# The scan of a hybrid decoder step with channels on the partitions: inputs kept in channel order, two heads in two halves of the output, the state part in the same sum, a minimum in place of the mask

## The chip, the core and the metric

The kernel runs on one core of one Trainium2 chip. The metric is the device time of one execution in microseconds (us). It is written in a language in which each engine's program is its own function, with explicit semaphores: TensorE (PE), VectorE (DVE), ScalarE (ACT), GpSimd (POOL) and SyncE (SP, which only issues transfers). Each engine runs its program in the order in which it is written. A semaphore is waited for with `wait_ge` and raised with `then_inc`.

## The reference, cut to what matters

One layer of a decoder for 512 prompt tokens and 8 sample tokens, all in float32. Of it, the state-space branch is what the change touches. There are 32 heads of 64 channels (2048 channels) in four groups `g`; a group has 8 heads `k`, and B and C of 128 states `n`. The scan goes by chunks of 128 tokens, so 4 chunks x 4 groups = 16 steps:

```
act = silu(conv_b + causal_conv4(xBC));  xs, B, C = split(act)
cs   = cumsum(dt * A)                    # within a chunk, per head
lmat = exp(where(causal, cs[l] - cs[s], -inf))
cb   = einsum('bclgn,bcsgn->bclsg', C, B)
y_diag = einsum('bclsgk,bcsgkp->bclgkp', cb[..., None] * lmat, xs * dt)
state  = state * exp(cs_last) + einsum('bclgn,bclgkp->bcgkpn', B, xs * dt * exp(cs_last - cs))
y_off  = einsum('bclgn,bcgkpn->bclgkp', C, state_before) * exp(cs)
y = (y_diag + y_off + d_skip * xs) * silu(z);  grouped rmsnorm;  projection
```

Beside it stand a pooling branch (`pool_in`), two gates (`gate_ssd`, `gate_pool`), a cross-attention, an MLP, and the same layer for the sample tokens, whose large states are streamed through.

## The kernel before, in words

**Projections.** All large products are tiles of 128 output columns. A float32 operand is split in two parts, and `gemm` (L371) sums three products (`w_hi` x `a_hi`, `w_hi` x `a_lo`, `w_lo` x `a_hi`) over 8 blocks of the depth, for two halves of 260 tokens, into one of two PSUM pairs `slot`. ACT makes `w_hi` (`split_hi`, L349) as soon as the GEMM two tiles earlier is done, DVE makes `w_lo` (`split_lo`, L356). Tiles come in this order: 24 of the convolution's input (`T_XBC`), 16 of z (`T_Z`), 8 of pool_in (`T_PU`), 8 of gate_ssd (`T_GA`), 8 of gate_pool (`T_GB`), and then the rest of the layer.

**Convolution.** For each of 24 tiles `conv_front` copies the product out of PSUM (ACT), does four taps on DVE, a tanh on ACT and the closing multiplication on DVE. Channels stand on the partitions, tokens along the free axis. The first 16 tiles (`xs`) go into `abuf`; behind the next GEMM PE turns each with four 128 x 128 transposes, and ACT copies it to `xs_tok`, with tokens on the partitions. The last 8 tiles stay as they are (`bc`: B and C).

**Scan.** The 16 steps are laid between the tiles of z (steps 1 to 8, two GEMMs a step, in the first step one) and of pool_in (steps 9 to 16, one GEMM a step, cut in two). PE's order in a z step:

```
step_a(c, gr)
if s > 1:
    gemm(pe, T_Z + 8 * c + 2 * gr, a_hi, a_lo)
step_b(c, gr, s)
gemm(pe, T_Z + 8 * c + 2 * gr + 1, a_hi, a_lo)
step_c(s)
```

Four more PSUM banks, `aux` 0 to 3, serve the scan. `step_a` makes the product of C and B (`cb`, bank 1), one transpose of B (bank 3), and rows (bank 0): a product with a bf16 mask of large negative numbers (`maskneg`), to which the cumulative sums of four heads are added. ACT takes exponentials of these rows with a bias per head (`decays`, four of 128 columns for four heads) and copies the turned B (`b_turned`). `step_b` makes the rows of the other four heads, y_off (C times the state, bank 2) and the state product (bank 3). DVE scales `xs_tok` by the time steps (`prep`: `xdt` and `xdd`), masks `cb` (`cbm`), multiplies the decays by it (`weights_a` and the end of `carry`), and in `carry` also scales y_off into `yacc` and updates the state. `step_c` makes the diagonal part, 8 products into bank 2, each with 128 weight columns (a head's weights) and 64 streamed columns (its `xdt`). `finish_y` adds that and the skip term to `yacc` and stores y over `xs_tok`. POOL makes the skip term, one operation a step (`skip_term`). Between them DVE and ACT serve the GEMMs: `z_tile` splits the next weights and makes `zs` (z times its sigmoid) out of PSUM; beside pool_in it is `split_lo` alone.

**After the scan.** PE turns the final state. Beside gate_ssd and gate_pool DVE, POOL and DMA queues work through the sample states: `decay_state` on POOL (n = 0 to 15), `recurrence_s` on DVE (L1200 for the first part, L1207 for the second). In the same loop PE turns y back to channel order, 4 transposes for each of 16 blocks (L1684), and DVE multiplies it by `zs` (L1237, `yt_ev`). From there the square (ACT), sums over pairs (POOL) and products with ones (`y_sums`, PE, between the tiles of gate_pool) lead to the grouped norm. `windows` on POOL makes the pooling branch's means.

## Time and profile before

| | |
|---|---|
| median of 3 runs | 1337.98 us (1337.47 to 1340.96) |
| the profiled execution | 1335.26 us, span 1333.5 us |
| PE, matmul | 1271.6 us busy, 95% of the span |
| DVE | 741.0 us, 56% |
| ACT | 450.8 us, 34% |
| POOL | 150.9 us, 11% |
| TensorE clock granted, mean | 0.979 of full speed |

The shares are means over the whole span, of which the change touches the first part: the convolution, the scan and the two gates. A stage that an engine fills can be gained or lost there microsecond for microsecond. In a stage where no engine is full, the chain of waits sets the time. The profiled execution carries a recorder, and its time stands beside the runs, not among them.

### The profile page before, as it was taken

Reading aid. Unit: us, or ns where it says so; the run is one execution under the profiler, and the core shown is the slowest. Engines: PE = TensorE matmul, PEld = TensorE weight load, DVE = VectorE, ACT = ScalarE, POOL = GpSimd, SP = SyncE. Lnnn points to the kernel's source line nnn. Section 1 sums busy time; section 2 is a strip of 40 time slices with the busy share of each in tenths; the row PEclk is TensorE's granted clock in tenths of the full one; section 3 lists DMA queues with packets and bytes.
Section 4 is the critical chain, followed back from the end, with each engine's and each line's share of the span. In section 5 each row is a group of like instructions: output and inputs, shape, how many; then the busy total and the mean of one; then the engine's idle time right before and its main releaser. Section 6 shows DMA issues by size and latency. Waiting matters only on the chain.

```text
span 1333.5 us, 23877 instructions
## 1 busy us (share of the span) xinstructions
PE 1271.6 (95%) x9801; PEld 1190.7 (89%) x9801; DVE 741.0 (56%) x1485; ACT 450.8 (34%) x752; POOL 150.9 (11%) x176
## 2 busy tenths in 40 slices
PE   6999999999998999799999997999999999999996
PEld 6999989998887888699999995459999999999995
DVE  5777866656778878863444448323543442433433
ACT  4444533333332135532234233223431331322422
POOL 1000002000114976200010000001000000000000
PEclk7999999999999989899999999999999999999998
DMA  6423322222124666242233639502322222323211
GB/s 222 116 68 90 87 73 67 65 64 64 33 80 141 211 189 188 82 140 86 94 127 131 234 111 337 196 4 64 111 95 80 83 92 95 94 94 95 96 64 64
DMA packets 139214, 147.54 MB, mean 111 GB/s; under 512 B 4210, under 2 KB 132386, under 8 KB 138817
## 3 DMA queue, kind: packets, MB, share of 16 engines
q1 hardware_dynamic: 119124, 126.98, 29.9%
q10 hardware_dynamic: 18096, 8.62, 2.3%
q0 software_dynamic: 1904, 10.65, 2.2%
q8 instruction: 68, 1.11, 0.4%
q14 instruction: 22, 0.18, 0.0%
HBM read 130.21 MB, written 16.68 MB: 110 GB/s over the span
## 4 chain that ended last, share of the span: by engine, by line
PE 85%; DVE 7%; ACT 2%; issue 2%; DMA 2%; POOL 1%; SPq 0%; DVEq 0%; ACTq 0%
PE slot L371 68%; PE slot L1863 2%; PE slot L1774 2%; PE aux L1625 2%; PE aux L1618 1%; PE aux L1619 1%; DVE junk L1388 1%; PE aux L1836 1%; ACT w_hi L349 1%; PE slot L1854 1%; DVE sring L1200 1%; DVE w_lo L356 1%; DMA vr<-in_conv_b 1%; DMA w_raw<-in_w_xo 1%; DVE junk_s L1207 1%
## 5 line engine op out<-in xcount | busy, mean ns | idle before, releaser
L356 DVE TENSOR_TENSOR w_lo<-w_raw,w_hi 128x1024 fp32r<-128x1024 f32 x186 | 232.7, 1251 | 350.0 <-ACT w_hi L349 349.8
L349 ACT ACTIVATE w_hi<-w_raw 128x1024 fp32r<-128x1024 f32 x186 | 196.9, 1059 | 563.0 <-PE slot L371 527.2
L371 PE MATMUL slot<-a_hi,w_hi 128*128 128x260 f32 x1408 | 297.3, 293 | 0.7 <-DVE a_lo L1429 0.7
L371 PE MATMUL slot<-a_hi,w_lo 128*128 128x260 f32 x1408 | 285.0, 284 | 0.0
L371 PE MATMUL slot<-a_lo,w_hi 128*128 128x260 f32 x1408 | 284.5, 284 | 0.0
L371 PEld LDWEIGHTS slot<-a_hi,w_hi 128*128 128x128 f32 x1408 | 221.1, 190 | 16.0 <-issue 12.5
L371 PEld LDWEIGHTS slot<-a_lo,w_hi 128*128 128x128 f32 x1408 | 218.6, 190 | 0.0
L371 PEld LDWEIGHTS slot<-a_hi,w_lo 128*128 128x128 f32 x1408 | 218.4, 190 | 0.0
L371 PE MATMUL slot<-b_hi,w_hi 128*128 128x260 f32 x640 | 129.0, 283 | 1.6 <-DVE gate_b L1259 1.6
L371 PE MATMUL slot<-c_hi,w_hi 128*128 128x260 f32 x640 | 129.4, 283 | 0.2 <-DVE c_lo L1341 0.2
L371 PE MATMUL slot<-b_hi,w_lo 128*128 128x260 f32 x640 | 129.0, 283 | 0.0
L371 PE MATMUL slot<-c_hi,w_lo 128*128 128x260 f32 x640 | 129.0, 283 | 0.0
L371 PE MATMUL slot<-b_lo,w_hi 128*128 128x260 f32 x640 | 128.7, 283 | 0.0
L371 PE MATMUL slot<-c_lo,w_hi 128*128 128x260 f32 x640 | 128.7, 283 | 0.0
L371 PEld LDWEIGHTS slot<-b_hi,w_hi 128*128 128x128 f32 x640 | 98.7, 188 | 1.8 <-issue 1.8
L371 PEld LDWEIGHTS slot<-c_hi,w_hi 128*128 128x128 f32 x640 | 98.6, 188 | 0.4 <-DVE c_lo L1341 0.4
L371 PEld LDWEIGHTS slot<-b_hi,w_lo 128*128 128x128 f32 x640 | 98.7, 188 | 0.0
L371 PEld LDWEIGHTS slot<-c_hi,w_lo 128*128 128x128 f32 x640 | 98.6, 188 | 0.0
L371 PEld LDWEIGHTS slot<-c_lo,w_hi 128*128 128x128 f32 x640 | 98.4, 188 | 0.0
L371 PEld LDWEIGHTS slot<-b_lo,w_hi 128*128 128x128 f32 x640 | 98.4, 188 | 0.0
L1445 DVE SCALAR_TENSOR_TENSOR rt<-slot,rstd 128x520 f32<-128x520 f32 x32 | 22.4, 700 | 82.3 <-PE slot L371 82.1
L1052 DVE SCALAR_TENSOR_TENSOR hbuf<-cbuf,cols,hbuf 128x512 f32<-128x512 f32 x72 | 54.1, 752 | 8.4 <-DVE hbuf L1052 1.1
(386 smaller groups left out, 1579.6 us busy)
## 6 DMA issues: line engine op xcount, KB each, us to landing
w_raw<-in_w_in SPq DMA_DIRECT2D x32, 1024.0 KB, 5.8
w_raw<-in_w_up SPq DMA_DIRECT2D x16, 1024.0 KB, 5.3
w_raw<-in_w_down SPq DMA_DIRECT2D x16, 1024.0 KB, 5.1
...
```

The source lines that it names most:

```text
L349: nc.scalar.activation(w_hi[:, t % 2], w_raw[:, t // 2 % 2, :, t % 2 * P:t % 2 * P + P], ACT.Copy).then_inc(hi_ready, 1)
L356: nc.vector.tensor_tensor(w_lo[:, t % 2], w_raw[:, t // 2 % 2, :, t % 2 * P:t % 2 * P + P], w_hi[:, t % 2].bitcast(F32), ALU.subtract).the ...
L371: last = nc.tensor.matmul(slot[t % 2][:, h, 0:HALF], w[:, t % 2, k, :], act[:, k, h * HALF:(h + 1) * HALF], start=(start and k == 0 and n ...
L1052: ins = nc.vector.scalar_tensor_tensor(out=h, in0=b[:, k:k + SEQ], scalar=cols[:, bass.ds(C_CW + CT * k + f, 1)], in1=h, op0=ALU.mult, op1 ...
L1200: ins = nc.vector.scalar_tensor_tensor(out=S, in0=aux[:, 0, gg * P:(gg + 1) * P], scalar=xdt_s[:, tt, b:b + 1], in1=S, op0=ALU.mult, op1=A ...
L1207: ins = nc.vector.tensor_tensor_reduce(junk_s[:, t, :], sring[n % SR][:, t, :], aux[:, 1, gg * P:(gg + 1) * P], 1.0, 0.0, ALU.mult, ALU.ad ...
L1388: ins = nc.vector.tensor_tensor_reduce(junk[:, m, h, :], cache[b % CR][:, m, h * XD:(h + 1) * XD], q_bank(b)[:, h // 2, h % 2 * XD:(h % 2 ...
L1445: nc.vector.scalar_tensor_tensor(out=halves(rt[k % 2][:]), in0=in_slot(t % 2), scalar=0.0, in1=halves(rstd[:]), op0=ALU.max, op1=ALU.mult) ...
L1618: nc.tensor.matmul(aux[:, 2, :], bc[:, GROUPS + gr, c * P:(c + 1) * P], state[:, gr, :], start=True, stop=True)
L1625: last = nc.tensor.matmul(aux[:, 2, j * HD:(j + 1) * HD], decay[:, j, :], xdt[:, j * HD:(j + 1) * HD], start=(j == 0), stop=(j == HPG - 1) ...
L1774: last = nc.tensor.matmul(slot[t % 2][:, 0, 0:MEM], w[:, t % 2, kk, :], u[:, kk, :], start=(kk == 0 and q == 0), stop=(kk == KT - 1 and q ...
L1863: last = nc.tensor.matmul(slot[h // 2][0:NS, 1, h % 2 * XD:(h % 2 + 1) * XD], p_diag[:, m, b, h, :], cache[n % CR][:, m, h * XD:(h + 1) * ...
```

## The change

`xs` stays in channel order, `abuf`, `xs_tok`, the transposes behind the convolution and those of y are gone. In the scan PE turns the part of `xs` that a step needs (bank 1), for `prep`. Both `step_c` operands swap their roles: `xdt` (64 columns) is the weight and the head's decay (128 columns) is streamed, so that y comes out with channels on the partitions, the two heads of a pair in partitions 0 to 63 and 64 to 127. The state part is summed into the same PSUM, as a product of the state with C times the exponential of the cumulative sum (`c_dec`: ACT one 512-column exponential, POOL the multiplication by C, twice a step). In place of the mask DVE takes a minimum (`cs_max`, as a maximum of negated values) ahead of the exponentials. `cb` and the turned B move to bank 2. The skip term is made in place in `xs` by POOL. `finish` adds y and then updates the state. The removed lines are those of the kernel above; left out are renamed semaphores, their counts, and at the start of the kernel four small POOL operations (`maskneg` and `identb`), one DMA of `d_skip` and one small ACT exponential (`ecs`) that go too.

```diff
         x_tok = at("x_tok", [P, NCH, D], R_2)
-        xs_tok = at("xs_tok", [P, NCH, D_INNER], R_2)
+        xs = at("xs", [P, XT_TILES + 1, SEQ], R_2)
...
         decay = at("decay", [P, HPG, P], g)
         xdt = at("xdt", [P, GW], g + 4096)
         xdd = at("xdd", [P, GW], g + 6144)
-        xskip = at("xskip", [P, GW], g + 8192)
-        yacc = at("yacc", [P, GW], g + 10240)
+        c_dec = at("c_dec", [P, HPG, P], g + 8192)
         b_tok = at("b_tok", [P, N_STATE], g + 12288)
...
+
+        def cb_bank():
+            return aux[:, 2, 0:P]
+
+        def bt_bank():
+            return aux[:, 2, P:2 * P]
...
-                pool.wait_ge(x_prep, s)
-                nc.gpsimd.tensor_tensor(
-                    xskip[:].rearrange("p (h d) -> p h d", h=HPG),
-                    xs_tok[:, c, gr * GW:(gr + 1) * GW].rearrange("p (h d) -> p h d", h=HPG),
-                    dskip[:, gr * HPG:(gr + 1) * HPG].unsqueeze(2).to_broadcast([P, HPG, HD]),
-                    ALU.mult).then_inc(skip_ready, 1)
+                pool.wait_ge(cb_ready, s)
+                part = xs[:, 4 * gr:4 * gr + 4, c * P:(c + 1) * P]
+                nc.gpsimd.tensor_tensor(part, part, exp_s[:, 4 * gr:4 * gr + 4, 2 * NS:2 * NS + 1].to_broadcast([P, 4, P]), ALU.mult)
+                for j0 in (0, 4):
+                    pool.wait_ge(cs_exp, 2 * s - 1 + j0 // 4)
+                    ins = nc.gpsimd.tensor_tensor(
+                        c_dec[:, j0:j0 + 4, :], c_dec[:, j0:j0 + 4, :],
+                        bc[:, GROUPS + gr, c * P:(c + 1) * P].unsqueeze(1).to_broadcast([P, 4, P]), ALU.mult)
+                ins.then_inc(skip_ready, 1)
...
-                    act.wait_ge(xtr2_done, t + 1 + i * 8)
-                    nc.scalar.activation(xs_tok[:, :, bass.ds(i * D + t * P, P)],
-                                         aux[:, t % 2, :].rearrange("p (c f) -> p c f", c=NCH),
-                                         ACT.Copy).then_inc(xtr2_evac, 1)
...
             def decays(sem_in, s, c, gr, j0, sem_out):
+
                 act.wait_ge(sem_in, s)
+                nc.scalar.activation(c_dec[:, j0:j0 + 4, :], aux[:, 0, :].rearrange("p (j l) -> p j l", j=4),
+                                     ACT.Exp).then_inc(cs_exp, 1)
+                act.wait_ge(cs_low, 2 * s - 1 + j0 // 4)
                 for j in range(j0, j0 + 4):
-                    last = nc.scalar.activation(decay[:, j, :], aux[:, 0, (j - j0) * P:(j - j0 + 1) * P], ACT.Exp,
+                    last = nc.scalar.activation(decay[:, j, :], decay[:, j, :], ACT.Exp, scale=-1.0,
...
             def b_turned(s):
-                act.wait_ge(cb_ready, s)
-                nc.scalar.activation(b_tok[:], aux[:, 3, 0:P], ACT.Copy)
+                act.wait_ge(bt_ready, 2 * s)
+                nc.scalar.activation(b_tok[:], bt_bank(), ACT.Copy).then_inc(exp_a, 1)
...
                     s = 4 * i + gr + 1
+                    decays(cb_ready, s, i, gr, 0, exp_a)
                     b_turned(s)
-                    decays(cb_ready, s, i, gr, 0, exp_a)
...
                 chain.loop(i, 24)
                 for t in range(8):
-                    conv_front(t + 1, abuf[(t + 1) % 2][:], act_ready, i)
+                    conv_front(t + 1, xs[:, bass.ds(i * 8 + t + 1, 1), :].rearrange("p k n -> p (k n)"), act_ready, i)
                 chain.end(2)
             dve.wait_ge(act_ready, 17)
...
-            def prep(c, gr):
+            def prep(s, c, gr):
                 hd = slice(gr * HPG, (gr + 1) * HPG)
-                xs = heads(xs_tok[:, c, gr * GW:(gr + 1) * GW])
-                nc.vector.tensor_tensor(heads(xdt[:]), xs, dtk[:, 0, c, hd].unsqueeze(2).to_broadcast([P, HPG, HD]), ALU.mult)
-                nc.vector.tensor_tensor(heads(xdd[:]), xs, dtd[:, c, hd].unsqueeze(2).to_broadcast([P, HPG, HD]),
+                dve.wait_ge(cb_ready, s)
+                nc.vector.tensor_tensor(heads(xdt[:]), heads(aux[:, 1, :]), dtk[:, 0, c, hd].unsqueeze(2).to_broadcast([P, HPG, HD]), ALU.mult)
+                nc.vector.tensor_tensor(heads(xdd[:]), heads(aux[:, 1, :]), dtd[:, c, hd].unsqueeze(2).to_broadcast([P, HPG, HD]),
                                         ALU.mult).then_inc(x_prep, 1)
-            def weights_a(s):
-                dve.wait_ge(cb_ready, s)
-                chain(nc.vector.tensor_tensor(cbm[:], aux[:, 1, 0:P], triu[:], ALU.mult))
-                dve.wait_ge(exp_a, s)
-                nc.vector.tensor_tensor(decay[:, 0:4, :], decay[:, 0:4, :], cbm[:].unsqueeze(1).to_broadcast([P, 4, P]), ALU.mult)
-
-            def carry(s, c, gr):
+            def cs_max(s, c, gr, j0):
+
+                dve.wait_ge(cs_exp, 2 * s - 1 + j0 // 4)
+                nc.vector.scalar_tensor_tensor(
+                    out=decay[:, j0:j0 + 4, :], in0=aux[:, 0, :].rearrange("p (j l) -> p j l", j=4), scalar=-1.0,
+                    in1=ncs[:, c, gr * HPG + j0:gr * HPG + j0 + 4].unsqueeze(2).to_broadcast([P, 4, P]),
+                    op0=ALU.mult, op1=ALU.max).then_inc(cs_low, 1)
+
+            def weights(j0):
+                return nc.vector.tensor_tensor(decay[:, j0:j0 + 4, :], decay[:, j0:j0 + 4, :],
+                                               cbm[:].unsqueeze(1).to_broadcast([P, 4, P]), ALU.mult)
+
+            def front(s, c, gr):
+                cs_max(s, c, gr, 0)
+                prep(s, c, gr)
+                dve.wait_ge(bt_ready, 2 * s - 1)
+                chain(nc.vector.tensor_tensor(cbm[:], cb_bank(), triu[:], ALU.mult))
+                dve.sem_inc(bt_ready, 1)
+                dve.wait_ge(exp_a, 2 * s - 1)
+                weights(0)
+
+            def second(s, c, gr):
+                cs_max(s, c, gr, 4)
+                dve.wait_ge(exp_b, s)
+                weights(4).then_inc(m_ready, 1)
+
+            def finish(s, c, gr):
+
                 hd = slice(gr * HPG, (gr + 1) * HPG)
-                dve.wait_ge(off_ready, s)
-                nc.vector.tensor_tensor(heads(yacc[:]), heads(aux[:, 2, :]), ecs[:, c, hd].unsqueeze(2).to_broadcast([P, HPG, HD]), ALU.mult)
+                part = xs[:, 4 * gr:4 * gr + 4, bass.ds(c * P, P)]
+                dve.wait_ge(y_mm, s)
+                dve.wait_ge(skip_ready, s)
+                nc.vector.tensor_tensor(part, aux[:, 2, :].rearrange("p (q l) -> p q l", q=4), part, ALU.add).then_inc(y_ready, 1)
                 chain(nc.vector.tensor_tensor(heads(state[:, gr, :]), heads(state[:, gr, :]),
                                               cdec[:, c, hd].unsqueeze(2).to_broadcast([P, HPG, HD]), ALU.mult))
-                nc.vector.tensor_tensor(state[:, gr, :], state[:, gr, :], aux[:, 3, :], ALU.add)
-                dve.wait_ge(exp_b, s)
-                nc.vector.tensor_tensor(decay[:, 4:8, :], decay[:, 4:8, :], cbm[:].unsqueeze(1).to_broadcast([P, 4, P]),
-                                        ALU.mult).then_inc(m_ready, 1)
-
-            def finish_y(s, c, gr):
-                dve.wait_ge(y_mm, s)
-                chain(nc.vector.tensor_tensor(yacc[:], yacc[:], aux[:, 2, :], ALU.add))
-                dve.wait_ge(skip_ready, s)
-                nc.vector.tensor_tensor(xs_tok[:, c, gr * GW:(gr + 1) * GW], yacc[:], xskip[:], ALU.add).then_inc(y_ready, 1)
+                nc.vector.tensor_tensor(state[:, gr, :], state[:, gr, :], aux[:, 3, :], ALU.add).then_inc(carried, 1)
...
-            dve.wait_ge(xtr2_evac, 18)
-            dve.wait_ge(bc_ready, 8)
+            dve.wait_ge(act_ready, 25)
             dve.wait_ge(spilled, 16)
             dve.wait_ge(st_zero, 1)
             dve.wait_ge(cs_v, 2)
             with dve.Fori(0, 2) as i:
-                chain.loop(i, 12)
+                chain.loop(i, 8)
                 for gr in range(GROUPS):
                     s = 4 * i + gr + 1
-                    prep(i, gr)
-                    weights_a(s)
+                    front(s, i, gr)
                     z_tile(T_Z + 2 * gr, 2 * gr, i)
-                    carry(s, i, gr)
+                    second(s, i, gr)
                     z_tile(T_Z + 2 * gr + 1, 2 * gr + 1, i)
-                    finish_y(s, i, gr)
+                    finish(s, i, gr)
                 chain.end(2)
             with dve.Fori(0, 2) as i:
-                chain.loop(i, 12)
+                chain.loop(i, 8)
                 for gr in range(GROUPS):
                     s = 8 + 4 * i + gr + 1
-                    prep(2 + i, gr)
-                    weights_a(s)
-                    carry(s, 2 + i, gr)
+                    front(s, 2 + i, gr)
+                    second(s, 2 + i, gr)
                     split_lo(dve, T_PU + gr + 2, i, 4)
-                    finish_y(s, 2 + i, gr)
+                    finish(s, 2 + i, gr)
                 chain.end(2)
...
             recurrence_s(0)
             for k in range(8):
                 split_lo(dve, T_GA + k + 2)
                 recurrence_s(k + 1)
                 for f in (2 * k, 2 * k + 1):
-                    dve.wait_ge(yt_mm, f + 1)
-                    nc.vector.tensor_tensor(zs[:, f, 0:SEQ], aux[:, 2 + f % 2, :], zs[:, f, 0:SEQ], ALU.mult).then_inc(yt_ev, 1)
+                    nc.vector.tensor_tensor(zs[:, f, 0:SEQ], xs[:, f, :], zs[:, f, 0:SEQ], ALU.mult).then_inc(yt_ev, 1)
             dve.wait_ge(yt_ev, 16)
...
                     gemm(pe, t + 1, a_hi, a_lo, i, 8)
-                    pe.wait_ge(act_ready, t + 1 + i * 8)
-                    pe.wait_ge(xtr2_evac, t + 1 + i * 8)
-                    for c in range(NCH):
-                        last = nc.tensor.transpose(aux[:, t % 2, c * P:(c + 1) * P], abuf[t % 2][:, c * P:(c + 1) * P], ident[:])
-                    last.then_inc(xtr2_done, 1)
             def turn_edge(n):
...
             pe.wait_ge(edge_ev, 6)
-            pe.wait_ge(bc_ready, 8)
+            pe.wait_ge(act_ready, 25)
             def rows_of_cs(c, gr, j0):
-                nc.tensor.matmul(aux[:, 0, :], identb[:], maskneg[:].unsqueeze(1).to_broadcast([P, 4, P]), start=True, stop=False)
                 n = 8 * c + 2 * gr + j0 // 4
-                return nc.tensor.matmul(aux[:, 0, :], pick_step[:, n:n + 1].to_broadcast([P, P]), cs_rows[:], start=False, stop=True)
-
-            def step_a(c, gr):
+                return nc.tensor.matmul(aux[:, 0, :], pick_step[:, n:n + 1].to_broadcast([P, P]), cs_rows[:], start=True, stop=True)
+
+            def step_a(c, gr, s):
                 ch = slice(c * P, (c + 1) * P)
-                nc.tensor.matmul(aux[:, 1, 0:P], bc[:, gr, ch], bc[:, GROUPS + gr, ch], start=True, stop=True)
-                nc.tensor.transpose(aux[:, 3, 0:P], bc[:, gr, ch], ident[:])
-                rows_of_cs(c, gr, 0).then_inc(cb_ready, 1)
+                rows_of_cs(c, gr, 0)
+                for q in range(4):
+                    last = nc.tensor.transpose(aux[:, 1, q * P:(q + 1) * P], xs[:, 4 * gr + q, ch], ident[:])
+                last.then_inc(cb_ready, 1)
+                if s > 1:
+                    pe.wait_ge(y_ready, s - 1)
+                nc.tensor.matmul(cb_bank(), bc[:, gr, ch], bc[:, GROUPS + gr, ch], start=True, stop=True)
+                nc.tensor.transpose(bt_bank(), bc[:, gr, ch], ident[:]).then_inc(bt_ready, 1)
             def step_b(c, gr, s):
-                pe.wait_ge(exp_a, s)
+                pe.wait_ge(exp_a, 2 * s)
                 pe.wait_ge(x_prep, s)
+                if s > 1:
+                    pe.wait_ge(carried, s - 1)
                 rows_of_cs(c, gr, 4)
-                nc.tensor.matmul(aux[:, 2, :], bc[:, GROUPS + gr, c * P:(c + 1) * P], state[:, gr, :], start=True, stop=True)
                 nc.tensor.matmul(aux[:, 3, :], b_tok[:], xdd[:], start=True, stop=True).then_inc(off_ready, 1)
-            def step_c(s):
+            def step_c(s, gr):
                 pe.wait_ge(m_ready, s)
-                for j in range(HPG):
-                    last = nc.tensor.matmul(aux[:, 2, j * HD:(j + 1) * HD], decay[:, j, :], xdt[:, j * HD:(j + 1) * HD],
-                                            start=(j == 0), stop=(j == HPG - 1), skip_group_check=True)
+                pe.wait_ge(skip_ready, s)
+                for q in range(4):
+                    def out(h):
+                        return aux[h * HD:(h + 1) * HD, 2, q * P:(q + 1) * P]
+                    for h in range(2):
+                        j = 2 * q + h
+                        nc.tensor.matmul(out(h), state[:, gr, j * HD:(j + 1) * HD], c_dec[:, j, :], start=True, stop=False)
+                    for h in range(2):
+                        j = 2 * q + h
+                        last = nc.tensor.matmul(out(h), xdt[:, j * HD:(j + 1) * HD], decay[:, j, :], start=False, stop=True)
                 last.then_inc(y_mm, 1)
             for c in range(NCH):
                 for gr in range(GROUPS):
                     s = GROUPS * c + gr + 1
-                    step_a(c, gr)
+                    step_a(c, gr, s)
                     if c < 2:
                         if s > 1:
...
-                for f in (2 * k, 2 * k + 1):
-                    if f < 2:
-                        pe.wait_ge(end_ev, 6 + f)
...
-                    else:
-                        pe.wait_ge(yt_ev, f - 1)
-                    for c in range(NCH):
-                        last = nc.tensor.transpose(aux[:, 2 + f % 2, c * P:(c + 1) * P], xs_tok[:, c, f * P:(f + 1) * P], ident[:])
-                    last.then_inc(yt_mm, 1)
             def y_sums(k):
                 if k == 0:
-                    pe.wait_ge(yt_ev, 16)
```

## Rows read from the trace of the kernel before

**Rows 1.** Windows, two stages: length; PE, PEld, DVE, ACT, POOL busy; clock; DMA share; GB/s.

```profile
36.00:136.00 100.00, 99.67 (x831) 98.95 (x832) 75.30 (x112) 43.01 (x65) 0.00 (x0) 1.00 0.31 86
...
412.00:482.00 70.00, 63.92 (x494) 58.90 (x495) 60.76 (x244) 13.44 (x18) 56.21 (x57) 0.98 0.71 212
```

**Rows 2.** Timeline of PE, a scan step beside z: start, length, line, output, inputs, shapes, count.

```profile
258.32 1.89 PE L1625 MATMUL aux<-xdt,decay 128*128 128x64 f32 x16
...
260.05 0.44 PE L1609 MATMUL aux<-bc 128*128 128x128 f32 x2
...
260.33 0.27 PE L1610 MATMUL aux<-ident,bc 128*128 128x128 f32 x1
...
260.44 0.38 PE L1602 MATMUL aux<-maskneg,identb 128*128 128x512 bf16 x1
...
260.89 0.41 PE L371 MATMUL slot<-a_hi,w_hi 128*128 128x260 f32 x2
...
267.12 1.02 PE L1618 MATMUL aux<-state,bc 128*128 128x512 f32 x2
...
267.97 0.59 PE L1619 MATMUL aux<-xdd,b_tok 128*128 128x512 f32 x1
...
274.57 1.89 PE L1625 MATMUL aux<-xdt,decay 128*128 128x64 f32 x16
```

**Rows 3.** Timeline of DVE after the second GEMM of that step.

```profile
259.68 1.23 DVE L356 TENSOR_TENSOR w_lo<-w_raw,w_hi 128x1024 fp32r<-128x1024 f32 x1 [3.52 <-ACT w_hi L349]
...
260.82 0.69 DVE L1131 SCALAR_TENSOR_TENSOR zs<-tz,slot 128x520 f32 x1
...
261.43 0.68 DVE L1124 TENSOR_TENSOR yacc<-yacc,aux 128x512 f32<-128x512 f32 x1
```

**Rows 4.** Timeline of a scan step beside pool_in, all engines.

```profile
353.05 1.14 ACT L704 ACTIVATE decay<-aux,ncs 128x128 f32<-128x128 f32 x4 [3.86 <-PE aux L1619]
...
355.71 2.00 PE L1625 MATMUL aux<-xdt,decay 128*128 128x64 f32 x16
...
356.93 0.58 ACT L738 ACTIVATE pu<-slot 128x520 f32 x1
...
360.72 0.28 DVE L1107 TENSOR_TENSOR cbm<-aux,triu 128x128 f32<-128x128 f32 x1
...
360.98 1.04 POOL L492 TENSOR_TENSOR xskip<-xs_tok,dskip 128x512 f32<-128x512 f32 x1 [9.12 <-DVE xdd L1102]
...
361.04 1.53 DVE L1109 TENSOR_TENSOR decay<-decay,cbm 128x512 f32<-128x512 f32 x1
...
366.41 2.00 PE L1625 MATMUL aux<-xdt,decay 128*128 128x64 f32 x16
```

**Rows 5.** Timeline of DVE, one tile of the convolution, first and last operation.

```profile
48.88 0.17 DVE L1047 COPY xedge<-cbuf 128x11 f32 x1 [0.51 <-ACT cbuf L660]
...
53.36 0.69 DVE L1060 SCALAR_TENSOR_TENSOR abuf<-tbuf,hbuf 128x512 f32<-128x512 f32 x1
```

**Rows 6.** Timeline at the end of gate_ssd and the start of gate_pool.

```profile
471.21 4.78 POOL L527 TENSOR_TENSOR sring<-sring,exp_s 128x1024 f32<-128x1024 f32 x2
...
481.31 2.16 DVE L1200 SCALAR_TENSOR_TENSOR sring<-aux,xdt_s,sring 128x128 f32<-128x128 f32 x8 [0.90 <-PE aux L1670]
...
485.17 1.28 DVE L1237 TENSOR_TENSOR zs<-aux,zs 128x512 f32<-128x512 f32 x2
...
486.52 0.19 POOL L554 COPY win_sum<-pu 128x1 f32<-128x1 f32 x1 [3.12 <-DVE zs L1237]
...
494.83 1.29 POOL L571 TENSOR_TENSOR ysq<-ysq,ysq 128x512 f32<-128x512 f32 x1
...
496.27 1.10 PE L1694 MATMUL aux<-ysq,ones 128*128 128x512 f32 x2
```

**Rows 7.** Windows of PE: length, busy us, clock, DMA share, GB/s.

```profile
430.00:433.00 3.00, 1.46 (x12) 1.00 0.39 93
...
481.00:484.00 3.00, 3.00 (x14) 0.50 0.41 118
```

73 lines of the change are left out of this document (30 added, 43 removed).

## The prediction, made before the result was known

> **What bounds the kernel now.** I read the page first: TensorE (PE) has by far the largest share of the span (the table above). That average hides the stages that the change touches, so I asked for windows by stage next, then for the timeline of one step in each. In the convolution PE is busy 99.67 of 100 us and the other engines have room; in the gate_ssd stage PE is at 63.92, DVE at 60.76 and POOL at 56.21 of 70 [rows 1]. So a microsecond taken from PE is worth a microsecond in the first, and not in the second. For the scan between them the timeline of single steps decides.
>
> The scan has 16 steps. In the first eight (beside z) one step holds two tile GEMMs and lasts 16.25 us, from 258.32 to 274.57 [rows 2]. Its PE work is C (`step_c`) 1.73, C.T B 0.28, one transpose 0.11, mask and cumulative rows together 0.45, y_off 0.85 and the state product 0.85; the rest is two GEMMs of 5.76. That adds up to the period: PE never waits there. In the last eight (beside pool_in) a step holds one GEMM cut in two and lasts 10.70 us, from 355.71 to 366.41 [rows 4], against 10.5 of the same PE work with one GEMM less: hardly any slack.
>
> **The change, part by part.** *PE work.* The convolution loses 16 times 4 transposes of 0.108, 6.9 us. The gates lose 64 more, some 7 us. Each step loses two mask products (0.45 less the 0.21 of the rows: 0.24 each) and y_off (0.85), gains 4 transposes (0.43), and C becomes 16 products of 64 weight columns and 128 streamed columns. fp32 products are two instructions each, as the count of 16 for 8 products shows [rows 2], so C is 32 instructions. A 128-column pass takes 0.108 (the transpose).
>
> Bounds of C: 32 x 0.108 = 3.46 if the instructions follow each other; half, 1.73, if the two heads, which write partitions 0 to 63 and 64 to 127 of one bank in alternation, run at once. No row shows two products at once. I take 1.75, narrowly: two alternating instructions share neither weight columns nor output partitions. The other end is a rival below.
>
> By the Trainium skill, "TensorEngine Tiling (Array Packing)", Key Properties, different tiles run their loads and matmuls in parallel, which would make C the lower end; the same section says that a change of tiling mode drains TensorE, which would cost something twice a step. No run here shows either.
>
> *Convolution.* DVE works on one tile from 48.88 to 54.05, 5.17 us [rows 5], under the 5.76 of a GEMM, and ACT loses a 512-column copy. So PE stays the bound and the 0.43 a tile is won: 6.9, less a little at the loop's edge: **-6.5**.
>
> *The new wait beside z.* The next `cb` product goes into bank 2 and waits for y_ready, DVE's add in `finish`. That add stands behind `z_tile` on DVE. With C starting at 258.32: after ACT's split of the next weights DVE's split at 259.68, zs at 260.82, the first add of `finish_y` at 261.43, 0.68 long [rows 3]. So y_ready comes 3.79 after C's start, 3.85 with a semaphore, whatever PE does; PE has only C 1.75, rows 0.21 and transposes 0.43 until then, and stands for 1.45. From there cb and transpose 0.39, GEMM 5.76, rows and state product 1.07, GEMM 5.76: a period of 16.85 against 16.25, +0.6, seven times **+4.4**. The work PE was spared is inside the wait.
>
> *The new chain beside pool_in.* Here everything is one chain from C to C, by pitches of the rows (a 512-column DVE operation starts 0.60 after the last, 0.72 if it needs its result; semaphores 0.06, PE's drain 0.31): C 1.75 + 0.31, y add 0.60, state times decay 0.72, state add 0.60, then minimum 0.62, two scalings 1.20, cbm 0.34, ACT's b_tok 0.34 (it now waits for cbm), rows and state product 1.07 + 0.31, ACT's 512-column exponential 0.64, minimum 0.76, four exponentials 1.20, weights 0.74 (durations of the 512-column ACT operation, 0.58, the 128-column cbm, 0.28, and the exponentials, 1.14, stand in [rows 4]). The part from the minimum on is 7.22; the whole is 11.2 against 10.70: +0.5, seven times **+3.5**. The step between the two stages: y add done at 3.79, state 1.3, 7.22, makes 12.3 against some 11.0, an estimate from the 10.5 of PE work and a short wait for the weights: **+1.3**. The first step has no GEMM to hide its front: before, b_tok and four exponentials (some 1.4); now 3.3, the part from the first exponential to b_tok: **+1.9**. The transposes of the final state wait for `carried`, which comes two DVE operations after the first add, where y_ready came one after it: **+0.7**.
>
> POOL's three operations a step (1.04 each) fit in time, but a DVE operation with both inputs in SBUF took 1.53 beside one, against the 0.68 of other 512-column ones [rows 3, 4]. The state product starts within 0.1 us of POOL's new skip; if it comes second the chain beside pool_in is 0.9 to 1.0 longer, up to +7. If never, 0. I take 0, by the order of the pitches.
>
> *Gates.* PE no longer turns y there, but PE waited there anyway. What counts is DVE and POOL. The multiplications of zs read PSUM and zs now (1.28 for two, not stretched [rows 6]); after, they read xs and zs, both in SBUF, like the 1.53 case. Sixteen times 0.68 is 10.9 us during which POOL stands, or as much the other way. POOL's decays 8 and 9 fill 471.21 to 475.99, number 8 alone until about 473.2 (an estimate, at 1.9 to 2.0 for one); the recurrence that needs it starts at 481.3. So 8.1 of the 10.9 are covered and 2.8 are not. What is late next: the last zs releases POOL's window sums (486.52, 3.12 idle for zs), which end in the add of 494.83 to 496.12; PE's ones product of 496.27 waits for that [rows 6]. So the delay passes to PE: **+2.8**. Bounds: -5, if the port costs nothing and the two tiles' last transposes (some 1.2) and the zs before them (0.6) come off each pair of tiles, less what POOL's chain takes back; +9, if each zs also waits for what POOL is doing.
>
> The Trainium skill, "SBUF — State Buffer", Summary: rules for kernel authors, says that of a VectorE operation with two SBUF inputs and a GpSimd operation that reads SBUF, the second to issue blocks fully until the first ends. That is the rule that speaks against moving the multiplication to SBUF; the row of 1.53 agrees with it, and by it the gates lose.
>
> *At nothing:* the start loses four small POOL operations and a DMA, behind the vector DMAs that PE waits for; ACT's decay row (0.2) goes.
>
> Sum: -6.5 + 4.4 + 3.5 + 1.3 + 1.9 + 0.7 + 2.8 = **+8.1**.
>
> **Rivals.** (1) *The halves do not overlap*: C 3.46. Beside z, y_ready comes with C's end: 3.46 + 0.31 + 0.74 = 4.51, a period of 17.5, 7 x 1.25 = 8.7; the step between 2.0; beside pool_in 12.9, 7 x 2.2 = 15.4. Sum -6.5 + 8.7 + 2.0 + 15.4 + 1.9 + 0.7 + 2.8 = +25.0. For it: every row shows one pass after another. Against: no row has two column halves.
> (2) *PE is the bound, the waits are hidden*: then PE's saving is the saving, 6.9 + 7 in convolution and gates and per step 0.48 + 0.85 - 0.43 = 0.9, 14.4 in all: about -28, or faster than before as soon as y_ready comes within 2.4 + 0.6 of C's start in place of 3.85. Against it: ACT's split, DVE's split and zs stand before the add in program order, and the times are those of [rows 3].
> (3) *The gates win* their lower bound, -5, and all else as above: +0.3, no measurable change. For it: PE did wait for zs there. Against: POOL at 56 of 70.
> (4) *The clock falls in the new waits.* Granted clock was 0.50 (1.2 GHz) in 481 to 484, after waits of PE for DVE; PE now stands 1.45 in each z step. A fall of 3 us at half clock costs 1.5, eight of them +12 on top. Against it: 430 to 433 held 1.5 of idle at full clock [rows 7], so this is small.
>
> **How the numbers follow.** The profiled execution took 1335.26 us (1.76 around its span), 2.7 under the median of the runs, 1337.98; I forecast for the median. Likeliest, chance 0.43: 1338 + 8.1 = 1346, own range 1338 to 1355 (gates -5 to +9, port in the scan 0 to +7, not all at once). Rival 1, chance 0.32: 1363. Rival 2, 0.09: about 1310. Rival 3, 0.12: 1338. Rival 4, 0.04: some 1358. The range leaves out rival 2 and the top: 1336 to 1367. A measurement of this kernel tells about 0.3% (4 us) from no change. Slower: 0.43 + 0.32 + 0.04, less 0.07 for the likeliest's low end, 0.72; same 0.12 + 0.07 less 0.01, 0.18; faster 0.10.
>
> **What would show it.** Right: conv tiles 5.8 apart; in z steps PE idle before the `cb` product, released by DVE's add, 16.9 from C to C; in pool_in steps 11.2 with idle before both `step_b` and C; C in about 1.75 with starts of the halves overlapping; zs at 1.2 to 1.7 where POOL runs, and POOL's decay 8 in the gates late. Wrong: C of 3.5 (rival 1), no idle before `cb` (rival 2), zs at 0.68 beside a busy POOL (rival 3), clock 0.5 in the scan (rival 4).

## The result, and the profile after

The changed kernel takes 1354.47 us (median of 4 runs, 1352.25 to 1356.53), the kernel before beside it 1337.72 (4 runs): a ratio of 1.0121, interval 1.0096 to 1.0146. It is slower, by 16.75 us. The forecast was 1346 (+8), with 1336 to 1367 around it; the likeliest case's own range went to 1355. So the direction came as forecast, the time lies within both ranges, and the change is twice the size that was forecast.

The profiled execution took 1356.5 us with a span of 1354.8, 21.3 more than the one before. That is more than the 16.75 of the medians: the profiled execution before was 2.5 under its median, the one after 2.0 over it. First the page, then two stretches by engine (the columns are those of [rows 1]; the gate_ssd stage now lies at 424 to 494):

```profile
span 1354.8 us, 24157 instructions
PE 1264.9 (93%) x9929; PEld 1183.7 (87%) x9929; DVE 747.0 (55%) x1485; ACT 467.7 (35%) x767; POOL 202.8 (15%) x204
```

```profile
36.00:136.00 100.00, 99.04 (x825) 98.56 (x823) 81.21 (x122) 39.25 (x54) 0.00 (x0) 1.00 0.35 97
424.00:494.00 70.00, 59.76 (x424) 56.33 (x423) 68.65 (x235) 13.43 (x18) 59.19 (x56) 0.90 0.73 212
```

PE was busy 6.7 us less and stood 28 us longer. The convolution is as full as before. In the gates DVE, at 60.76 of 70 before, is now at 68.65, and PE's clock at 0.90 in place of 0.98. By stage, between starts of the same PE instructions in both traces:

| from, to | before | after | change | forecast |
|---|---|---|---|---|
| start, transposes of the pooled rows (17 tiles) | 143.57 | 137.06 | -6.5 | -6.5 |
| ... first C | 65.98 | 69.07 | +3.1 | +1.9 |
| ... eighth C (z) | 113.77 | 118.00 | +4.2 | +4.4 |
| ... ninth C | 10.99 | 12.67 | +1.7 | +1.3 |
| ... sixteenth C (pool_in) | 74.82 | 82.28 | +7.5 | +3.5 |
| ... first spread of the samples' B and C | 8.34 | 10.00 | +1.7 | +0.7 |
| ... fifth spread (gate_ssd) | 62.51 | 64.12 | +1.6 | +2.8 for this row and the next |
| ... first pooling product (gate_pool) | 67.73 | 73.64 | +5.9 | |
| ... end | 785.79 | 787.96 | +2.2 | 0 |

The last row is no effect of the change: in nine of the ten experiments below it is 785.5 to 786.7, in one 787.7. So the scan beside z came as forecast. Too small were the chain beside pool_in, the gates, and what stands in no term of the sum: TensorE's granted clock.

*Where the clock fell.* PE alone, in three stretches, before and after (length, PE's busy time and instructions, clock, DMA share, GB/s): up to the first C; the turning of the state, with run 3 (below) as a third line; and from the product with ones that waits for POOL's second add of squares (496.27 before, 512.58 after) to the end of gate_pool.

```profile
143.57:209.55 65.98, 62.76 (x493) 0.95 0.23 67
137.06:206.13 69.07, 64.45 (x494) 0.90 0.23 64
...
409.13:417.47 8.34, 5.88 (x49) 1.00 0.12 30
419.08:429.08 10.00, 7.34 (x64) 0.83 0.08 22
412.81:421.46 8.65, 5.84 (x64) 1.00 0.11 26
...
496.27:547.71 51.44, 46.64 (x333) 1.00 0.55 167
512.58:566.84 54.26, 49.42 (x333) 0.94 0.49 147
```

Length less busy time is what PE waited. Up to the first C it waited 1.4 longer (in the first step 2.96 for `b_tok`, where it waited 1.40 before) and was busy 1.7 longer. In the turning of the state it waited 0.2 longer and was busy 1.5 longer; in run 3, where the clock did not fall there, the row is 8.65. In the last stretch it waited the same, and the same 333 instructions took 2.8 longer. So some 6 us of the 21.3 are work at the lower clock. Up to the first C this varies from execution to execution: with the changed layout the row is 68.3 to 71.1 in the ten traces that have it, at clocks of 0.93 to 0.88.

*Beside z.* Timeline of one step, PE and DVE (start, length, line, output and inputs; in brackets the idle time before it and what ended it); it answers to [rows 2, 3]:

```profile
256.66 0.44 PE L1634 MATMUL aux<-c_dec,state 128*64 128x128 f32 x4
256.93 0.39 PE L1637 MATMUL aux<-decay,xdt 128*64 128x128 f32 x4
...
257.93 1.22 DVE L355 TENSOR_TENSOR w_lo<-w_raw,w_hi 128x1024 fp32r<-128x1024 f32 x1 [2.17 <-ACT w_hi L348]
...
258.56 0.50 PE L1602 MATMUL aux<-cs_rows,pick_step 128*128 128x512 f32 x1
...
259.07 0.69 DVE L1139 SCALAR_TENSOR_TENSOR zs<-tz,slot 128x520 f32 x1
...
259.67 0.68 DVE L1131 TENSOR_TENSOR xs<-aux,xs 128x512 f32 x1
...
260.41 0.49 PE L1613 MATMUL aux<-bc 128*128 128x128 f32 x2 [0.91 <-DVE xs L1131]
...
273.53 0.44 PE L1634 MATMUL aux<-c_dec,state 128*64 128x128 f32 x4
```

C starts at 256.66, the next work at 258.56: 32 instructions in 1.90. Split, zs and the add of y follow each other on DVE; the product of C and B starts 3.75 after C's start (forecast 3.85), released by the add. PE idles 0.91 ahead of it (forecast 1.45: C and the products behind it took longer than counted). The period is 16.87 (forecast 16.85). The clock is 1.00 here in spite of the wait.

*Beside pool_in.* First one step's chain, from C at 372.61; the next C starts 11.64 later:

```profile
372.61 0.44 PE L1634 MATMUL aux<-c_dec,state 128*64 128x128 f32 x4 [0.79 <-DVE decay L1108]
...
374.74 0.69 DVE L1131 TENSOR_TENSOR xs<-aux,xs 128x512 f32 x1 [0.50 <-PE aux L1637]
...
382.19 1.28 ACT L699 ACTIVATE decay<-decay,ncs 128x128 f32<-128x128 f32 x4 [0.97 <-DVE decay L1102]
383.51 0.69 DVE L1108 TENSOR_TENSOR decay<-decay,cbm 128x512 f32<-128x512 f32 x1 [1.45 <-ACT decay L699]
```

Then the state's scaling on DVE beside POOL's skip term, in the step that is 12.67 long and in this one:

```profile
351.30 1.05 POOL L486 TENSOR_TENSOR xs<-xs,exp_s 128x512 f32<-128x512 f32 x1 [4.58 <-PE aux L1609]
351.47 1.42 DVE L1132 TENSOR_TENSOR state<-state,cdec 128x512 f32<-128x512 f32 x1
...
375.34 0.68 DVE L1132 TENSOR_TENSOR state<-state,cdec 128x512 f32<-128x512 f32 x1
375.53 1.41 POOL L486 TENSOR_TENSOR xs<-xs,exp_s 128x512 f32<-128x512 f32 x1 [4.56 <-PE aux L1609]
```

Both operations read two inputs from SBUF. Whoever starts second takes longer: DVE 1.42 in place of 0.68, or POOL 1.41 in place of 1.05. DVE lost this race in one of the seven steps; in the other six it started 0.2 ahead.

*In the gates.* PE's spreads of the sample tokens' B and C (L1681) and that product with ones (L1697), each with PE's wait ahead of it in brackets; the first spread before (L1670) stands on top:

```profile
417.47 0.71 PE L1670 MATMUL aux<-bc_s,pick 16*128 16x512 f32 x2 [0.43 <-DVE bc_s L1172]
...
429.08 0.72 PE L1681 MATMUL aux<-bc_s,pick 16*128 16x512 f32 x2 [0.43 <-DVE bc_s L1177]
443.45 0.71 PE L1681 MATMUL aux<-bc_s,pick 16*128 16x512 f32 x2 [1.92 <-DVE y_s L1212]
460.74 0.82 PE L1681 MATMUL aux<-bc_s,pick 16*128 16x512 f32 x2 [3.32 <-DVE y_s L1212]
477.25 0.73 PE L1681 MATMUL aux<-bc_s,pick 16*128 16x512 f32 x2 [2.60 <-DVE y_s L1212]
493.20 0.73 PE L1681 MATMUL aux<-bc_s,pick 16*128 16x512 f32 x2 [1.97 <-DVE y_s L1212]
...
512.58 2.05 PE L1697 MATMUL aux<-ysq,ones 128*128 128x512 f32 x2 [4.58 <-POOL ysq L568]
```

PE, freed of the 64 transposes, waits in one piece ahead of each spread for DVE, and at 512.58 for POOL. From the first spread to the product with ones, at 496.27 before [rows 6], the gates take 78.80 before and 83.50 after. DVE's multiplications by zs, 0.68 each before (here the least, the median and the longest in ns), and PE's clock behind two of the waits (columns as above):

```profile
L1242 DVE TENSOR_TENSOR zs<-xs,zs x16: 678/686/2397, 443.3 to 501.0; 128x512 f32<-128x512 f32 x16
```

```profile
444.00:446.00 2.00, 2.00 (x10) 0.54 0.99 262
...
516.00:518.00 2.00, 2.00 (x9) 0.50 0.97 315
```

So two theories stood for the gates: the multiplications wait for POOL, or the clock at 1.2 GHz costs the time.

### The profile page after: what moved, and what is told of

Read it like the earlier page. It is cut to its first block, busy times and chain, and to the rows that moved or that the text cites. A ratio compares the mean times of both kernels' runs of the same rounds, so it can differ in the third digit from the quotient of the medians.

```text
span 1354.8 us, 24157 instructions
## 1 busy us (share of the span) xinstructions
PE 1264.9 (93%) x9929; PEld 1183.7 (87%) x9929; DVE 747.0 (55%) x1485; ACT 467.7 (35%) x767; POOL 202.8 (15%) x204
## 4 chain that ended last, share of the span: by engine, by line
PE 79%; DVE 13%; ACT 3%; issue 2%; POOL 2%; DMA 1%; DVEq 0%; SPq 0%; ACTq 0%
PE slot L370 62%; PE slot L1777 3%; PE slot L1866 2%; DVE w_lo L355 2%; DVE sring L1205 1%; PE aux L1634 1%; DVE junk_s L1212 1%; PE aux L1623 1%; PE aux L1637 1%; PE aux L1839 1%; DVE zs L1242 1%; PE slot L1857 1%; DMA x_tok<-in_x_prompt 1%; DVE decay L1102 1%; POOL win_sum L552 1%
## 5 line engine op out<-in xcount | busy, mean ns | idle before, releaser
L355 DVE TENSOR_TENSOR w_lo<-w_raw,w_hi 128x1024 fp32r<-128x1024 f32 x186 | 236.6, 1272 | 336.5 <-ACT w_hi L348 336.5
L370 PE MATMUL slot<-a_hi,w_hi 128*128 128x260 f32 x1408 | 300.9, 295 | 0.7 <-DVE a_lo L1434 0.7
L370 PE MATMUL slot<-a_hi,w_lo 128*128 128x260 f32 x1408 | 288.0, 287 | 0.0
L370 PE MATMUL slot<-a_lo,w_hi 128*128 128x260 f32 x1408 | 287.8, 287 | 0.0
L370 PEld LDWEIGHTS slot<-a_hi,w_hi 128*128 128x128 f32 x1408 | 223.9, 193 | 15.2 <-issue 13.4
L370 PEld LDWEIGHTS slot<-a_lo,w_hi 128*128 128x128 f32 x1408 | 222.0, 193 | 0.0
L370 PEld LDWEIGHTS slot<-a_hi,w_lo 128*128 128x128 f32 x1408 | 221.8, 193 | 0.0
L699 ACT ACTIVATE decay<-decay,ncs 128x128 f32<-128x128 f32 x128 | 41.0, 391 | 52.4 <-DVE decay L1102 52.4
```

Source lines behind the costliest of these rows:

```text
L355: nc.vector.tensor_tensor(w_lo[:, t % 2], w_raw[:, t // 2 % 2, :, t % 2 * P:t % 2 * P + P], w_hi[:, t % 2].bitcast(F32), ALU.subtract).the ...
L370: last = nc.tensor.matmul(slot[t % 2][:, h, 0:HALF], w[:, t % 2, k, :], act[:, k, h * HALF:(h + 1) * HALF], start=(start and k == 0 and n ...
L699: last = nc.scalar.activation(decay[:, j, :], decay[:, j, :], ACT.Exp, scale=-1.0, bias=ncs[:, c, gr * HPG + j:gr * HPG + j + 1])
```

## The experiments

Ratios are to the kernel before, run beside them. Medians of that kernel were 1337 to 1339.

**1. C without neighbours in different halves.** All heads of one half first, then those of the other.

```diff
-                for q in range(4):
...
-                    for h in range(2):
+                for h in range(2):
+                    for q in range(4):
```

> The changed kernel with the products of step_c in another order: first all of the heads in partitions 0 to 63, then all of those in 64 to 127, so that no two neighbours write different halves. Theory A (neighbours in different halves run at once; C took 1.9 us for 32 instructions): C becomes 3.5, y_ready in a z step comes at about 4.5 after C's start in place of 3.85, a z step 17.5 in place of 16.85, a pool_in step 13.2 in place of 11.6, in all some 16 us slower than the changed kernel (about 1370). Theory B (an instruction with 64 weight columns simply takes half as long, whatever its neighbour): C stays at 1.9 and the time at 1354.

1370.48, ratio 1.0239 (1.0204 to 1.0274). C and the next work, on PE:

```profile
259.07 0.43 PE L1633 MATMUL aux<-c_dec,state 128*64 128x128 f32 x2
...
262.33 0.50 PE L1602 MATMUL aux<-cs_rows,pick_step 128*128 128x512 f32 x1
```

3.26 in place of 1.90: theory A. Pool_in steps became 13.1 (91.72 for seven). Neighbours in different halves do run at once: in the trace of the changed kernel the products of the two halves start 0.01 apart, pair by pair. Rival 1 would have been this kernel.

**2. zs from PSUM.** ACT copies each block of xs into the PSUM banks that the transposes used, DVE reads it there.

```diff
+                    nc.scalar.activation(aux[:, 2 + f % 2, :], xs[:, f, :], ACT.Copy).then_inc(exp_b, 1)
...
-                    nc.vector.tensor_tensor(zs[:, f, 0:SEQ], xs[:, f, :], zs[:, f, 0:SEQ], ALU.mult).then_inc(yt_ev, 1)
+                    nc.vector.tensor_tensor(zs[:, f, 0:SEQ], aux[:, 2 + f % 2, :], zs[:, f, 0:SEQ], ALU.mult).then_inc(yt_ev, 1)
```

> The changed kernel, but ACT copies each block of xs to PSUM in the gate_ssd stage and DVE's multiplication by zs reads it there, as in the kernel before. Theory A (the gates lost 7.5 us because the multiplication reads both inputs from SBUF and waits for POOL: a pair took 2.4 to 3.6 us in place of 1.28): pairs go back to 1.3, and the time falls by 7 to 9 us, to about 1346. Theory B (the gates lost it because PE, which has less to do there, waits in one piece, after which its clock stands at half: five such falls in place of one): PE still waits for DVE between pairs, the falls stay, and the time falls by no more than 2 us.

1348.04, ratio 1.0078 (1.0057 to 1.0098): 6.4 less.

```profile
L1251 DVE TENSOR_TENSOR zs<-aux,zs x16: 678/682/686, 443.8 to 493.9; 128x512 f32<-128x512 f32 x16
```

No multiplication is stretched, and the gate_ssd stage falls from 64.12 to 56.90, which is 5.6 under the kernel before. Gate_pool stays at 73.68, with the same wait of PE for POOL's add, and it is taken up in run 7:

```profile
505.91 1.63 PE L1706 MATMUL aux<-ysq,ones 128*128 128x512 f32 x2 [4.42 <-POOL ysq L568]
```

**4. The same cost put into the kernel before.** Its multiplications read a block of the scan's output in SBUF; y is not the turned one there, and nothing else changes.

```diff
-                    nc.vector.tensor_tensor(zs[:, f, 0:SEQ], aux[:, 2 + f % 2, :], zs[:, f, 0:SEQ], ALU.mult).then_inc(yt_ev, 1)
+                    nc.vector.tensor_tensor(zs[:, f, 0:SEQ], xs_tok[:, 3, 0:SEQ], zs[:, f, 0:SEQ], ALU.mult).then_inc(yt_ev, 1)
```

> The kernel before, with one operand changed: in the gate_ssd stage the 16 multiplications by zs read a block of the scan's output in SBUF in place of the turned block in PSUM, so that y is not the turned one there; PE still turns every block and DVE still waits for it. It adds the suspected cost alone to the kernel before. Theory A (two inputs in SBUF wait for POOL): pairs of 1.28 become 2.4 on average and the stage 4 to 8 us longer, about 1343. Theory B (the clock): no change, 1338, pairs at 1.3.

1347.25, ratio 1.0078 (1.0058 to 1.0098).

```profile
L1237 DVE TENSOR_TENSOR zs<-xs_tok,zs x16: 676/850/2401, 431.1 to 492.4; 128x512 f32<-128x512 f32 x16
```

Ten us from one operand, with nothing taken from PE, more than was expected: gate_ssd 62.51 to 70.47, gate_pool 67.73 to 70.11. The product with ones:

```profile
502.89 2.04 PE L1694 MATMUL aux<-ysq,ones 128*128 128x512 f32 x2 [2.46 <-POOL ysq L571]
```

Run 2 and this one settle the operand's part. From the first spread to the product with ones the gates take 78.80 before, 83.50 after, 76.23 in run 2 (from 429.68) and 86.26 in run 4 (from 416.63). So the operand costs 7.3 (after against run 2) to 7.5 (run 4 against before), and the transposes that went give 2.6 back (run 2 against before). The 5.6 of gate_ssd alone overstates that: before, the fifth spread stood behind transposes that waited for zs, now it does not, and 3.0 come back as a wait in gate_pool. Behind the product with ones the clock falls in run 4 too, after a wait of 2.46, and that stretch is 54.32 in place of 51.44.

**6. Idle products on PE ahead of its waits**, against the clock.

```diff
+            def filler(n):
+                for _ in range(n):
+                    nc.tensor.matmul(aux[:, 3, :], ident[:], ones[:].unsqueeze(1).to_broadcast([P, 4, P]), start=True, stop=True)
```

> The changed kernel with idle products on PE in the two gate stages, ahead of the places where it waits: two of 0.85 us ahead of the waits of 2 to 3.3 us for the sample states' recurrences (four places) and four ahead of the 4.6 us wait for POOL's sum. They add no work to other engines; the granted clock should stay at 1.0. Theory A (the clock at half after the waits costs the gates time): all five falls are on the path, and their loss, some 1.7 us for each of four and 3.4 for the last, comes back: about 1345. Theory B (DVE and POOL set these stages, a slower PE stands in its own slack): no change, 1354. Between the two: the four falls between the tiles of gate_ssd are slack and only the last, where products and a GEMM of 7.5 in place of 6.0 follow on the path, comes back: 3 us, about 1351.5.

1357.77, ratio 1.0139 (1.0114 to 1.0164): no gain, nearer 3 us lost.

```profile
443.41 0.72 PE L1681 MATMUL aux<-bc_s,pick 16*128 16x512 f32 x2
...
460.72 0.90 PE L1681 MATMUL aux<-bc_s,pick 16*128 16x512 f32 x2 [3.14 <-DVE y_s L1212]
```

```profile
444.00:446.00 2.00, 2.00 (x17) 1.00 0.93 244
```

Behind the first filler the clock stays at 1.00 where it was 0.54, the two GEMMs end 1.5 earlier, and the next spread starts at 460.72 in place of 460.74: DVE had it all along. So a slow PE there stood in its own slack. The filler ahead of the fourth spread did the same (477.26), and the fifth then started at 493.22 in place of 493.20. Behind the third and the fifth spread the clock fell as before; there PE's next waits in the changed kernel, 2.60 and 4.58, show the slack. At the last wait the filler did not cover all; PE still stood 2.81 and the clock fell, so that one is not decided by this run. The product with ones came 1.7 later behind the fifth spread (21.08 for 19.38): one more multiplication by zs met POOL and took 1.77, and the last of them was that much later.

**7. POOL's window sum behind the second add of squares**, on top of run 2.

```diff
-                if k == 1:
-                    pool.wait_ge(yt_ev, 16)
-                if k in (1, 4):
-                    windows(6 + k // 4, win_sum)
+                if k == 4:
+                    windows(7, win_sum)
                 add_pair(k)
+                if k == 1:
+                    pool.wait_ge(yt_ev, 16)
+                    windows(6, win_sum)
```

> The kernel of the run with zs from PSUM, and POOL's last but one window sum (8.4 us) moved behind the second add of squares, on which PE's product with ones waits. Theory A (the delay of the last zs passes to PE through POOL's window sum: PE waited 4.4 us there and then ran at half clock): the wait goes, and the clock stays up behind it; 5 to 7 us faster than that run, about 1342. Theory B (the states' decays behind the window sum, and the recurrences that need them, are late instead): PE waits at the next tile in place of this one, and the time stays within 2 us of 1348.

1339.76, ratio 1.0004 (0.9986 to 1.0023): 8.3 less than run 2. Gate_pool falls from 73.68 to 65.93.

```profile
497.80 1.28 POOL L568 TENSOR_TENSOR ysq<-ysq,ysq 128x512 f32<-128x512 f32 x1 [1.70 <-ACT ysq L762]
...
501.82 1.02 PE L1707 MATMUL aux<-ysq,ones 128*128 128x512 f32 x2
```

The wait is gone, the two products take 1.02 in place of 2.05 in the changed kernel, and the clock stays at 1.00 to the end of the stage. The wait was 4.4, so 3 of the 7.75 are slow work behind it. All traces agree with that: from the product with ones to the end of gate_pool it is 51.2 in runs 7, 8 and 10, where the clock did not fall behind it, and 54.2 to 54.5 in runs 1 to 6 and 9, where it did. Whether the kernel before would gain from this order of POOL too was not run.

**3. finish ahead of the second z_tile** on DVE, beside z.

```diff
-                    z_tile(T_Z + 2 * gr + 1, 2 * gr + 1, i)
                     finish(s, i, gr)
+                    z_tile(T_Z + 2 * gr + 1, 2 * gr + 1, i)
```

> The changed kernel with two calls on DVE exchanged beside z: finish (the add of y, then the state) ahead of the second z_tile (weights split and zs). Theory A (the z steps lose to the add that stands behind the split and zs on DVE): the add starts as soon as C is done, y_ready comes 2.8 after C's start in place of 3.85, PE's wait before the product of C and B falls from 0.91 to 0 or 0.1, seven steps of 16.85 become about 15.95, the time falls by 6 us, to about 1348. Theory B (the weights split and zs, now later, delay the next GEMM or the front of the next step instead): steps stay at 16.8, with a new wait ahead of step_b or of a GEMM, and the time stays at 1354.

1347.80, ratio 1.0083 (1.0062 to 1.0104): 6.7 less.

```profile
253.13 0.44 PE L1634 MATMUL aux<-c_dec,state 128*64 128x128 f32 x4
...
255.25 0.69 DVE L1131 TENSOR_TENSOR xs<-aux,xs 128x512 f32 x1 [3.08 <-PE aux L1637]
...
256.00 0.49 PE L1613 MATMUL aux<-bc 128*128 128x128 f32 x2
...
269.12 0.44 PE L1634 MATMUL aux<-c_dec,state 128*64 128x128 f32 x4
```

DVE now waits for C, PE for nothing: a period of 15.99, under the 16.25 of [rows 2]. Beside z that is 6.0 in all. The price is 0.8 in the step between the stages (13.45), and 1.4 came from the turning of the state, where the clock did not fall this time.

**5. The rows' signal ahead of the state product**, beside pool_in.

```diff
-                rows_of_cs(c, gr, 4)
-                nc.tensor.matmul(aux[:, 3, :], b_tok[:], xdd[:], start=True, stop=True).then_inc(off_ready, 1)
+                rows_of_cs(c, gr, 4).then_inc(off_ready, 1)
+                nc.tensor.matmul(aux[:, 3, :], b_tok[:], xdd[:], start=True, stop=True)
```

> The changed kernel with one signal moved: in step_b the rows of the other four heads raise off_ready, in place of the state product behind them, so that ACT's exponential and DVE's minimum start 0.85 earlier. Theory A (beside pool_in a chain from C through the rows, ACT's 512-column exponential, the minimum, four exponentials and the weights sets the step; PE stands 0.79 before each C): that wait is gone, steps of 11.6 become about 10.85, the time falls by 6 us, to about 1348. Theory B (PE or the first half of the step, to the rows, is the bound and fills what is won): steps stay above 11.4, the time above 1352.

1354.23, ratio 1.0108 (1.0083 to 1.0134): nothing won, yet for neither reason given. The wait before C is gone as in theory A, and the steps are 11.8:

```profile
362.56 1.05 POOL L486 TENSOR_TENSOR xs<-xs,exp_s 128x512 f32<-128x512 f32 x1 [4.58 <-PE aux L1609]
363.02 1.14 DVE L1132 TENSOR_TENSOR state<-state,cdec 128x512 f32<-128x512 f32 x1
```

C comes earlier against DVE's split of the weights, the add of y starts 2.4 to 2.8 behind C in place of 2.1, and now POOL's skip starts first (DVE 1.51 in the next step). The race that DVE lost once is lost as a rule.

**9. The same with POOL's skip behind its first multiplication of c_dec.**

```diff
-                pool.wait_ge(cb_ready, s)
...
-                nc.gpsimd.tensor_tensor(part, part, exp_s[:, 4 * gr:4 * gr + 4, 2 * NS:2 * NS + 1].to_broadcast([P, 4, P]), ALU.mult)
                 for j0 in (0, 4):
...
+                    if j0 == 0:
+                        pool.wait_ge(cb_ready, s)
+                        nc.gpsimd.tensor_tensor(part, part, exp_s[:, 4 * gr:4 * gr + 4, 2 * NS:2 * NS + 1].to_broadcast([P, 4, P]), ALU.mult)
```

> The kernel of the run with the rows' signal moved, and on POOL the skip term put behind the first multiplication of c_dec, so that no POOL operation starts beside DVE's scaling of the state. Theory A (the 0.8 that the signal won beside pool_in was taken back by DVE's state scaling, which there starts just behind POOL's skip and takes 1.1 to 1.5 in place of 0.68): the scaling takes 0.68 in each step, steps of 11.8 become about 11.0, and the time falls by 5 to 7 us, to about 1348. Theory B (the step is bound elsewhere, by DVE's split of the weights and ACT's order): steps stay above 11.5, the time stays at 1354.

1350.57, ratio 1.0094 (1.0075 to 1.0114): seven steps in 77.74 in place of 82.75, so 11.1 each, as theory A had it. The whole gained 3.7, not 5 to 7; in its profile gate_pool is 1.8 longer, because one more multiplication by zs met POOL and took 1.76, as in run 6.

**8. and 10. Together.** Run 8 takes edits 2, 3, 5 and 7, with the rows also ahead of step_b's waits; run 10 adds POOL's order of run 9 and puts the state product behind the GEMM's second half. What is new in the two, PE's part (step_s is run 10's alone):

```diff
             def step_b(c, gr, s):
+                pe.wait_ge(cs_low, 2 * s - 1)
+                rows_of_cs(c, gr, 4).then_inc(off_ready, 1)
+
+            def step_s(s):
                 pe.wait_ge(exp_a, 2 * s)
...
-                rows_of_cs(c, gr, 4)
-                nc.tensor.matmul(aux[:, 3, :], b_tok[:], xdd[:], start=True, stop=True).then_inc(off_ready, 1)
+                nc.tensor.matmul(aux[:, 3, :], b_tok[:], xdd[:], start=True, stop=True)
...
                         gemm(pe, T_PU + 4 * (c - 2) + gr, a_hi, a_lo, kts=range(4, 8))
+                    step_s(s)
                     step_c(s, gr)
```

> The changed kernel with the edits together: finish ahead of the second z_tile, zs from PSUM, POOL's order, the signal of the rows, and in step_b the rows ahead of the waits for b_tok, xdd and the state (they need only that the first rows have been read, which the first minimum tells). If the losses stand in separate stages and so add up: 6.7 beside z, 6.4 and 6 in the gates, 6 to 9 beside pool_in, from 1354.5 to about 1328, which is 9 under the kernel before. If they overlap (a stage's gain is taken back by the next wait): 1335 to 1345.

> The kernel with the edits together, POOL's skip behind the first c_dec as in the run beside this, and the state product behind the second half of the GEMM (it stood 0.7 before it for b_tok). Theory A (the scan beside pool_in is then bound by PE and by the chain of DVE alike, at about 10.5 a step in place of 11.65): 9 us less than the run with the edits together, about 1325, 14 under the kernel before. Theory B (a next wait takes it back, as after the signal): above 1331.

Run 8: 1334.35, ratio 0.9955 (0.9937 to 0.9973); beside pool_in it stayed at 81.11, again with the race lost, and 0.4 to 0.9 of wait for b_tok ahead of the state product. So the gains did not simply add up to the 1328 that were expected for that case. Run 10: 1321.41, ratio 0.9880 (0.9860 to 0.9901). DVE's scaling of the state in its 16 steps, and two successive C beside pool_in:

```profile
L1142 DVE TENSOR_TENSOR state<-state,cdec x16: 681/681/683, 210.0 to 406.2; 128x512 f32<-128x512 f32 x16
```

```profile
362.45 0.44 PE L1648 MATMUL aux<-c_dec,state 128*64 128x128 f32 x4
...
372.69 0.44 PE L1648 MATMUL aux<-c_dec,state 128*64 128x128 f32 x4
```

10.24 a step, under the 10.70 of [rows 4]. This version has the change's layout and is 1.2% faster than the kernel before; how much of that the kernel before would gain from the orders alone was not run.

## Why the prediction was right, and where it was not

**What came as forecast.** The convolution won 6.5 with a start that was 1.0 late (so 7.5 in itself). C is near its lower bound (1.90 for 1.75); run 1 shows the other (3.26) and its 1370 against rival 1's 1363. Beside z the new wait for y_ready, its place and the period came as worked out (7 x 0.60 is 4.2; the 4.4 of the sum is a slip), and run 3 shows that it was DVE's order alone. The whole was forecast at half its size. The time is within the likeliest case's range by half a microsecond, because the bounds of the gates (+9) and of the race beside pool_in (+7) were wide, and not because the sum was close.

**Beside pool_in, mis-sized: +7.5 for +3.5.** The mechanism, one chain from C to C, was right. Six steps were about 11.6 in place of 11.2. The four exponentials, which now read SBUF, take 1.28 and not 1.14, and the weights start 1.32 behind them (forecast 1.20); C to the add of y is 2.13 (2.06), and three hand-overs among DVE's and ACT's operations were counted 0.06 to 0.10 too short. The step between the stages, +1.7 for +1.3, holds the same chain. The seventh is the race, about 1.1 longer: 0.74 for the stretched scaling, and 0.35 because the add of y ahead of it came later behind C, for which no run shows the reason. The prediction had named the race as a bound (0.9 to 1.0 a step) and set it at nothing "by the order of the pitches". DVE's lead of 0.2 was thin: in runs 5 and 8 it is lost as a rule, and in runs 9 and 10, with POOL's skip moved, it is gone.

**The gates, mis-sized: +7.5 for +2.8.** That the multiplication would wait for POOL was right (runs 2 and 4). Its size was not: of 10.9 the prediction held 8.1 for covered, and up to the product with ones the operand cost 7.3 to 7.5. The 2.6 that came back, because PE no longer turned y, was left out of the sum; it stood only in the lower bound. That makes +4.7 where the sum had 2.8. The other 2.8 is the stretch behind that product, where PE had stood 4.58 for POOL's add and then worked at half clock.

**The clock, set at nothing.** Rival 4 priced a fall of the clock about rightly (1.5 for one; the turning of the state was busy 1.5 longer), but looked for it in the z steps and dismissed it because 1.5 of idle had held full clock [rows 7]. Beside z the waits of 0.91 did hold 1.00. The falls came behind longer waits that the change made or lengthened: 2.96 in the scan's first step, 2.23 ahead of the turning of the state (with it +1.7 for +0.7), and 4.58 in gate_pool. Together they cost some 6 us of the profiled difference; the falls between the tiles of the gates were slack (run 6).

**The other rivals.** Rival 2 needed y_ready within 3.0 of C's start, and that is what run 3 makes beside z (2.8). Rival 3, the gates winning, is run 7, at 1339.76 against its 1338.
